# Expert weights in transfers of two tiles, staged pairs four and six in the first page buffer

## The chip, the cores and the metric

The kernel runs on one core of one Trainium2 chip. The metric is the device time of one execution in microseconds (us). One core has TensorE (PE, matrix products), VectorE (DVE), ScalarE (ACT), GpSimd (POOL) and SyncE (SP), which here issues nearly all transfers, and 16 DMA engines, which carry them.

## The reference

One step of a one-layer decoder over 256 prompt tokens and 8 sample tokens: projections, block-sparse attention over a paged cache, a short convolution, cross-attention, a layer norm, and then a mixture of 32 experts, of which each token takes 4. The expert part is what the change touches:

```python
def expert_block(args):
    xb, e = args
    gu = xb @ w_gate_up[e] + b_gate_up[e]          # (1024) @ (1024 x 2048)
    g, u = jnp.split(gu, 2, axis=-1)
    g = jnp.minimum(g, SWIGLU_LIMIT)
    u = jnp.clip(u, -SWIGLU_LIMIT, SWIGLU_LIMIT)
    hid = (u + 1.0) * g * jax.nn.sigmoid(SWIGLU_ALPHA * g)
    return hid @ w_down[e] + b_down[e]             # (1024) @ (1024 x 1024)
...
y = layernorm(alpha * x1 + sum over a token's 4 experts of weight * expert(x1))
```

All is float32. One expert has 8 MiB of gate/up weights and 4 MiB of down weights; all 32 are read once, 384 MiB in all.

## The kernel before

The first third of the span is attention and routing. Then the experts come in order, e = 0 to 31. Tokens are gathered into blocks of 32 rows; an expert with up to 32 tokens has one block, one with more has two, three or four, and there are 51 blocks for these inputs.

The weights of an expert are cut into tiles of 1 MiB (128 partitions x 2048 numbers): eight gate/up tiles, called t0 to t7 here (k in the code), and four down tiles. Each has a fixed home: `gate_up_w` holds the eight, `down_w` the four. Besides, `staged` lies in the first page buffer (`RA`, "pages_a" in the trace), which attention no longer needs; it has room for three more tiles (`STAGED`): t0, t1 and t2 of the next expert land there, and POOL copies each to its home once the home is free (`stage_in` and `gu_used` are waited for).

PE works on one block so: the bias (L934), then t0, t1, t2 (`gate_up_tile`, L943), then the turning of the hidden rows of the block before (`turn_hidden`, L969), t3, the four down tiles for the block before (`down`, L992), then t4 to t7. In two blocks of four the tokens of later blocks are gathered between t4 and t5 and turned after t5 (L915 to L927); in one of four, `add_quad` (L1004) stands after t5. After t7, VectorE and ScalarE make the block's hidden rows (`hidden`, L1952 to L1959), which the turning in the next block waits for.

SP issues all weight transfers into one queue, in program order, and each with its wait: a homed gate/up tile waits until PE has used the tile before it in that home in the *last* block of the expert before (`gu_used`), a down tile likewise (`dn_used`), a staged tile until POOL has emptied its place. The order for an expert e is: three staged tiles, t3 to t7, four down tiles. Because down(e-1) runs inside the first block of expert e, after t3, the down tiles of e can be asked only then.

Named below: expert 6 (three blocks, behind expert 5 with four), 16 and 23 (three blocks each); in the trace, their last blocks start at 535.5, 840.3 and 1058.7 us.

## Time and profile before

| | us |
|---|---|
| median of 3 runs | 1324.04 (1320.74 to 1330.34) |
| the profiled execution, its own time | 1330.0 |
| its span, first to last instruction | 1328.3 |
| PE busy in it | 1026.0 |
| all transfers | 499.13 MB, mean 376 GB/s over the span |
| packets of the SP queue | 66336 |

The span is one execution; it lies at the upper end of the three runs. A busy time says how long an engine had work, not that the work set the end. The rows that tell what waits for what stand below.

### The profile page before, as it was taken

The numbers are of one execution on the slowest core, as the hardware profiler recorded it, in microseconds if no ns is written. First come the engines' busy times: TensorE is split into PE (matmuls) and PEld (weight loads), VectorE is DVE, ScalarE is ACT, GpSimd is POOL, SyncE is SP. The second block draws the span as 40 slices with busy tenths as digits, with TensorE's granted clock in tenths as the row PEclk, the third lists the DMA queues.
The fourth block names the chain that finished last, engine by engine and source line by source line (L and its number), as shares of the span: only waits on it lengthen the run. The fifth ranks groups of instructions, "written<-read, shape, count | busy, mean of one in ns | idle before, by whom it ended". The sixth has DMA issues, their size and how long they took to land.

```text
span 1328.3 us, 20414 instructions
## 1 busy us (share of the span) xinstructions
PE 1026.0 (77%) x7278; PEld 399.1 (30%) x7279; DVE 558.8 (42%) x952; ACT 229.0 (17%) x504; POOL 326.0 (25%) x228
## 2 busy tenths in 40 slices
PE   7997678986995899855466559966779975958956
PEld 5775343433331233211012113221212321222313
DVE  1699775438441445521112114522415451234414
ACT  1212352222211111200000101100111110101112
POOL 2576731204611110112221111111112102221110
PEclk9999588987997999977777769977989997889979
DMA  9986889898999949699999999899999989999992
GB/s 362 398 316 248 340 331 330 356 370 338 396 422 422 422 185 363 274 422 421 422 422 422 422 422 422 324 411 422 421 422 422 386 343 423 421 422 422 422 422 100
DMA packets 72404, 499.13 MB, mean 376 GB/s; under 512 B 7357, under 2 KB 7930, under 8 KB 19034
## 3 DMA queue, kind: packets, MB, share of 16 engines
q1 hardware_dynamic: 66336, 429.88, 79.1%
q0 software_dynamic: 4688, 67.26, 12.7%
q10 hardware_dynamic: 1354, 1.65, 0.3%
q8 instruction: 16, 0.26, 0.1%
q14 instruction: 10, 0.08, 0.0%
HBM read 496.06 MB, written 2.71 MB: 375 GB/s over the span
## 4 chain that ended last, share of the span: by engine, by line
DMA 41%; PE 36%; DVE 8%; POOL 6%; issue 5%; SPq 3%; ACT 1%; POOLq 0%; ACTq 0%; DVEq 0%
DMA pages_a<-in_w_gate_up 28%; PE bank L943 12%; PE bank L992 10%; DMA down_w<-in_w_down 7%; POOL gate_up_w L1521 3%; DMA gate_up_w<-in_w_gate_up 2%; DVE down_w L1583 2%; PE bank L727 2%; PE bank L816 2%; SPq L530 1%; PE bank L1004 1%; DMA pages_b<-in_cache_k,page_row 1%; PE bank L969 1%; PE bank L599 1%; DMA pages_b<-in_cache_v,page_row 1%
## 5 line engine op out<-in xcount | busy, mean ns | idle before, releaser
L943 PE MATMUL bank<-gate_up_w,pages_b 128*32 128x512 f32 x3264 | 446.5, 655 | 214.5 <-POOL gate_up_w L1521 208.4
L1521 POOL COPY gate_up_w<-pages_a 128x2048 f32<-128x2048 f32 x90 | 171.4, 1910 | 763.4 <-DMA pages_a<-in_w_gate_up 632.2
L1927 DVE TENSOR_TENSOR pages_b<-bank,work 32x512 f32<-32x512 f32 x100 | 68.4, 684 | 471.2 <-ACT work L1290 469.5
L943 PEld LDWEIGHTS bank<-gate_up_w,pages_b 128*32 128x32 f32 x3264 | 90.1, 114 | 456.2 <-POOL gate_up_w L1521 283.1
L992 PE MATMUL bank<-down_w,pages_b 128*32 128x512 f32 x1632 | 188.3, 594 | 12.2 <-DMA down_w<-in_w_down 12.2
L1290 ACT ACTIVATE work<-bank 32x512 f32<-32x512 f32 x100 | 58.8, 588 | 225.5 <-PE bank L992 224.3
L992 PEld LDWEIGHTS bank<-down_w,pages_b 128*32 128x32 f32 x1632 | 50.7, 110 | 145.6 <-issue 115.1
L1284 ACT ACTIVATE pages_b<-bank 128x256 f32<-128x256 f32 x51 | 19.5, 383 | 376.5 <-PE bank L969 376.5
L1952 DVE TENSOR_SCALAR pages_b<-bank 128x256 f32<-128x256 f32 x51 | 21.6, 424 | 143.4 <-PE bank L943 143.4
L599 PE MATMUL bank<-x_cols,gate_up_w 128*128 128x264 f32 x256 | 61.0, 400 | 0.6 <-ACT x_cols L1128 0.6
L599 PEld LDWEIGHTS bank<-x_cols,gate_up_w 128*128 128x128 f32 x256 | 49.9, 197 | 13.1 <-issue 2.3
L1295 ACT ACTIVATE pages_b<-pages_b 128x256 f32<-128x256 f32 x51 | 21.2, 417 | 177.7 <-DVE pages_b L1952 177.7
L1583 DVE TENSOR_REDUCE down_w<-pages_b 128x32 f32<-128x2048 f32 x20 | 45.3, 2280 | 2.4 <-POOL pages_b L1420 2.2
L1004 PE MATMUL bank<-pages_b 128*128 128x264 f32 x192 | 45.9, 393 | 0.0
L1420 POOL TENSOR_TENSOR pages_b<-pages_b,gate_up_w 128x2048 f32<-128x2048 f32 x8 | 36.1, 4527 | 33.7 <-ACT gate_up_w L1134 25.1
L1577 DVE TENSOR_TENSOR pages_b<-pages_b,bank 128x2048 f32<-128x2048 f32 x12 | 27.4, 2279 | 38.9 <-ACT gate_up_w L1134 25.9
L1935 DVE TENSOR_TENSOR pages_b<-pages_b,bank 128x264 f32<-128x264 f32 x96 | 41.2, 430 | 4.9 <-PE bank L1004 3.6
L1004 PEld LDWEIGHTS bank<-pages_b 128*128 128x128 f32 x192 | 35.3, 189 | 15.7 <-issue 10.1
L727 PE MATMUL bank<-gate_up_w,x_cols 128*128 128x512 f32 x64 | 31.0, 640 | 3.5 <-DVE x_cols L1773 3.5
L915 PE MATMUL bank<-x_cols,pages_b 128*64 128x512 bf16 x200 | 31.5, 395 | 2.3 <-POOLq L1512 2.3
L969 PEld LDWEIGHTS bank<-consts,pages_b 128*128 128x128 f32 x102 | 16.1, 206 | 55.1 <-issue 28.7
L1956 DVE SCALAR_TENSOR_TENSOR pages_b<-pages_b 128x256 f32<-128x256 f32 x51 | 29.2, 573 | 5.7
(370 smaller groups left out, 1060.8 us busy)
## 6 DMA issues: line engine op xcount, KB each, us to landing
gate_up_w<-in_w_gate_up SPq DMA_DIRECT2D x166, 1024.0 KB, 15.3
down_w<-in_w_down SPq DMA_DIRECT2D x128, 1024.0 KB, 10.8
pages_a<-in_w_gate_up SPq DMA_DIRECT2D x90, 1024.0 KB, 16.3
gate_up_w<-in_w_in SPq DMA_DIRECT2D x4, 2048.0 KB, 18.8
gate_up_w<-in_w_out SPq DMA_DIRECT2D x1, 4096.0 KB, 18.3
pages_a<-in_w_in SPq DMA_DIRECT2D x1, 2048.0 KB, 25.8
pages_a<-in_w_mem_kv SPq DMA_DIRECT2D x1, 2048.0 KB, 27.7
down_w<-in_cache_mem_v SPq DMA_DIRECT2D x1, 2048.0 KB, 16.7
```

The lines of the kernel that those rows point to most:

```text
L599: last = pe.matmul(out[:, 0:T], w, x_cols[:, k, :], start=(k == 0), stop=(k == KC - 1))
L727: last = pe.matmul(banks[half][0:rows, :], o_cols[:, j, c * PARTS:c * PARTS + rows], w_o[:, j, half * HALF:(half + 1) * HALF], start=(j == ...
L915: pe.matmul(p_gather[half * PAIR:(half + 1) * PAIR, :], slot_hot_b[:, c, :], x_pieces[c][piece][:, half * HALF:(half + 1) * HALF], start=( ...
L943: last = pe.matmul(p_gu[side][g * SLOTS:(g + 1) * SLOTS, :], xg_t[:, k % 4, k // 4, side * SLOTS:(side + 1) * SLOTS], gate_up_w[:, k, :].r ...
L992: last = pe.matmul(p_down[at_row:at_row + SLOTS, :], hid_t[:, r, k, :], down_rows[:, k, r, h * HALF:(h + 1) * HALF], start=(k == 0), stop= ...
L1004: pe.matmul(bank[5 + u % 3][:, 0:T], quad_rows[:, u * PARTS:(u + 1) * PARTS], slot_weight_t, start=True, stop=True).then_inc(sum_ready, 1)
L1290: act.activation(down_part[h * PAIR:h * PAIR + SLOTS, :], bank[1][h * PAIR + SLOTS:(h + 1) * PAIR, :], ACT.Copy)\
L1420: pool.tensor_tensor(pages, pages, q_wide[b % 4].unsqueeze(1).broadcast_to([PARTS, 4, AW]), ALU.mult)\
L1521: pool.tensor_copy(gate_up_w[:, k, :], staged[:, k, :]).then_inc(gu_in[k], 16)
L1583: last = dve.tensor_reduce(scores[:, 4 * q:4 * q + 4, b * HEADS:(b + 1) * HEADS], page_quarter(b, q).rearrange("p (g h d) -> p g h d", g=4 ...
L1927: dve.tensor_tensor(quad_rows[block * SLOTS:(block + 1) * SLOTS, h * HALF:(h + 1) * HALF], bank[1][h * PAIR:h * PAIR + SLOTS, :], down_par ...
L1935: dve.tensor_tensor(expert_sum[:, u, :], expert_sum[:, u, :], bank[5 + u % 3][:, 0:T], ALU.add)\
```

## The change

A transfer is now 2 MiB: a pair of tiles, and one row of a partition is 16 KiB in one piece, where it was 8 KiB. For that, tile k of the gate/up weights holds other rows of the matrix (row 256j + 2p + r for pair j, partition p, r = 0 or 1), the turned tokens are taken with the same stride, and the down weights are laid out in pairs before the launch (`down_pairs`). Expert 0 is still loaded by single tiles of 8 KiB rows.

`STAGED` is 4: now t4 to t7 of the next expert (pairs 2 and 3) land in the page buffer and are copied by POOL, in two copies of twice the size, and t0 to t3 (pairs 0 and 1) go straight to their home. The order in SP's loop is: both staged pairs of expert e+1, both down pairs of e, both homed pairs of e+1. A homed pair waits until both tiles of its home were used by the last block of e. PE's order of work is as it was; it waits once for each pair. The gain and bias of the last layer norm, which lay in the end of the first page buffer, move to `gate_up_w[:, 4]` and are loaded at the very end.

```diff
-    STAGED = 3
+    STAGED = 4
+    HOMED = KC - STAGED
...
-            def load_expert(e, first):
-
-                last = sp.value_load(last_block[0:1, bass.ds(e - 1, 1)], min_val=0, max_val=MAX_BLOCKS - 1)
-                for k in range(first, KC):
-                    sp.wait_ge(gu_used, last * KC + (k + 1))
-                    sp.dma_start(gate_up_w[:, k, :],
-                                 gu_k[bass.ds(e, 1), :, k, :].rearrange("a p n -> (a p) n")).then_inc(gu_in[k], 16)
-                for k in range(DK):
-                    sp.wait_ge(dn_used, last * DK + (k + 1))
-                    sp.dma_start(down_tiles[:, k, :],
-                                 dn_k[bass.ds(e, 1), :, k, :].rearrange("a p n -> (a p) n")).then_inc(dn_in[k], 16)
-
-            load_expert(1, 0)
-            with sp.Fori(2, E) as e:
-                for k in range(STAGED):
-                    sp.wait_ge(gu_in[k], e * 16)
-                    sp.dma_start(staged[:, k, :],
-                                 gu_k[bass.ds(e, 1), :, k, :].rearrange("a p n -> (a p) n")).then_inc(stage_in[k], 16)
-                load_expert(e, STAGED)
+            gu_next = w_gate_up[0, 1:E].rearrange("e (j p r) n -> e p j (r n)", p=PARTS, r=2)
+
+            def load_next_homed(e, pairs_j):
+
+                last = last_of(e)
+                for j in pairs_j:
+                    sp.wait_ge(gu_used, last * KC + (2 * j + 2))
+                    sp.dma_start(gate_up_w[:, 2 * j:2 * j + 2, :].rearrange("p r n -> p (r n)"),
+                                 gu_next[bass.ds(e, 1), :, j, :].rearrange("a p n -> (a p) n")).then_inc(gu_in[j], 16)
+
+            def load_next_staged(e):
+
+                for j in range(HOMED // 2, KC // 2):
+                    at_pair = 2 * j - HOMED
+                    sp.wait_ge(gu_in[j], e * 16 + 32)
+                    sp.dma_start(staged[:, at_pair:at_pair + 2, :].rearrange("p r n -> p (r n)"),
+                                 gu_next[bass.ds(e, 1), :, j, :].rearrange("a p n -> (a p) n")).then_inc(stage_in[at_pair // 2], 16)
+
+            def load_downs(e):
+
+                last = last_of(e - 1)
+                for j in range(DK // 2):
+                    sp.wait_ge(dn_used, last * DK + (2 * j + 2))
...
+            load_next_homed(0, range(KC // 2))
+            with sp.Fori(1, E - 1) as e:
+                load_next_staged(e)
+                load_downs(e)
+                load_next_homed(e, range(HOMED // 2))
+            load_downs(E - 1)
...
-                pe.wait_ge(gu_in[k], e * 16 + 16)
+                if k % 2 == 0:
+                    pe.wait_ge(gu_in[k // 2], e * 16 + 32)
...
+                for j in range(HOMED // 2, KC // 2):
+                    at_pair = 2 * j - HOMED
+                    pool.wait_ge(stage_in[at_pair // 2], e * 16 - 16)
+                    pool.wait_ge(gu_used, last * KC + (2 * j + 2))
+                    pool.tensor_copy(gate_up_w[:, 2 * j:2 * j + 2, :], staged[:, at_pair:at_pair + 2, :]).then_inc(gu_in[j], 16)
...
+            sp.wait_ge(gu_used, last_no * KC + 5)
+            sp.dma_start(ln2_gain, ln2_g[0][None, :].broadcast_to([PARTS, D])).then_inc(ln2_in, 16)
```

SP's loop over the experts before: the transfers of one expert, with what each waits for (gate_up_in is `gu_in`, gate_up_tiles_used is `gu_used`, down_tiles_used is `dn_used`).

```order
L530 ISA [waits gate_up_in0]
L530 DMA pages_a<-in_w_gate_up 128x2048
...
L519 ISA [waits gate_up_tiles_used]
L519 DMA gate_up_w<-in_w_gate_up 128x2048
...
L523 ISA [waits down_tiles_used]
L523 DMA down_w<-in_w_down 128x2048
...
L527 COMPARE_AND_BRANCH
```

The homed tiles (L519) stand between the staged ones and the downs. The same loop after the change:

```order
L534 ISA [waits gate_up_in2]
L534 DMA pages_a<-in_w_gate_up 128x4096
L534 ISA [waits gate_up_in3]
...
L542 ISA [waits down_tiles_used]
L542 DMA down_w<-in_w_down 128x4096
...
L526 ISA [waits gate_up_tiles_used]
L526 DMA gate_up_w<-in_w_gate_up 128x4096
...
L546 COMPARE_AND_BRANCH
```

The homed pairs (L526) now come last in the round, behind the downs of the expert before. PE within a block before, each line the first matmul of a step with its wait:

```order
L943 MATMUL bank<-gate_up_w,pages_b 32x512 [waits gate_up_in2]
...
L969 MATMUL bank<-consts,pages_b 128x128 [waits hidden]
...
L943 MATMUL bank<-gate_up_w,pages_b 32x512 [waits gate_up_in3]
...
L992 MATMUL bank<-down_w,pages_b 32x512 [waits down_in0]
...
L943 MATMUL bank<-gate_up_w,pages_b 32x512 [waits gate_up_in4]
...
L943 MATMUL bank<-gate_up_w,pages_b 32x512 [waits gate_up_in7]
```

The tile that SP asks for last, number 7, is the last that PE takes. The same stretch after the change, where a number is that of a pair:

```order
L966 MATMUL bank<-gate_up_w,pages_b 32x512 [waits gate_up_in1]
...
L992 MATMUL bank<-consts,pages_b 128x128 [waits hidden]
...
L1016 MATMUL bank<-down_w,pages_b 32x512 [waits down_in0]
...
L1016 MATMUL bank<-down_w,pages_b 32x512 [waits down_in1]
...
L966 MATMUL bank<-gate_up_w,pages_b 32x512 [waits gate_up_in2]
...
L966 MATMUL bank<-gate_up_w,pages_b 32x512 [waits gate_up_in3]
```

The pair that SP asks for last is now pair 1, t2 and t3; the turning, t3, the downs and t4 to t7 stand behind it.

## Rows read from the trace of the kernel before

**Rows 1.** The page: busy engines, and DMA in 40 slices.

```profile
PE 1026.0 (77%) x7278; PEld 399.1 (30%) x7279; DVE 558.8 (42%) x952; ACT 229.0 (17%) x504; POOL 326.0 (25%) x228
...
DMA  9986889898999949699999999899999989999992
```

**Rows 2.** The page: the chain that ended last, by line.

```profile
DMA pages_a<-in_w_gate_up 28%; PE bank L943 12%; PE bank L992 10%; DMA down_w<-in_w_down 7%; POOL gate_up_w L1521 3%; DMA gate_up_w<-in_w_gate_up 2%; DVE down_w L1583 2%; PE bank L727 2%; PE bank L816 2%; SPq L530 1%; PE bank L1004 1%; DMA pages_b<-in_cache_k,page_row 1%; PE bank L969 1%; PE bank L599 1%; DMA pages_b<-in_cache_v,page_row 1%
```

**Rows 3.** Windows: us; PE, PEld, DVE, ACT, POOL busy; PE clock, DMA share, GB/s.

```profile
262.00:268.00 6.00, 6.00 (x37) 3.75 (x34) 0.75 (x1) 1.54 (x1) 1.48 (x2) 1.00 1.01 431
482.00:498.00 16.00, 15.33 (x144) 4.74 (x140) 10.07 (x19) 3.05 (x7) 4.00 (x3) 1.00 0.00 0
496.00:500.00 4.00, 3.78 (x34) 1.38 (x38) 3.93 (x5) 0.38 (x1) 3.76 (x2) 1.00 0.23 47
500.00:504.00 4.00, 4.00 (x38) 1.25 (x34) 3.49 (x4) 1.49 (x3) 0.00 (x0) 1.00 0.72 264
521.00:530.00 9.00, 9.00 (x90) 2.79 (x82) 2.19 (x7) 1.01 (x3) 0.00 (x0) 1.00 1.01 429
600.00:640.00 40.00, 23.54 (x166) 5.73 (x170) 5.38 (x12) 3.61 (x8) 11.30 (x6) 0.73 1.01 421
840.00:848.00 8.00, 7.33 (x74) 2.29 (x66) 7.26 (x8) 0.80 (x2) 5.76 (x3) 1.00 0.41 164
1058.00:1066.00 8.00, 7.33 (x74) 2.28 (x66) 6.83 (x8) 0.80 (x2) 5.76 (x3) 1.00 0.31 113
```

**Rows 4.** Timeline of SP: start us, us, what it asks for.

```profile
497.92 9.69 SPq L519 DMA_DIRECT2D gate_up_w<-in_w_gate_up  x5
...
845.63 9.69 SPq L519 DMA_DIRECT2D gate_up_w<-in_w_gate_up  x5
```

**Rows 5.** Timeline of PE in a one-block expert, with idle time before.

```profile
631.75 1.94 PE L943 MATMUL bank<-gate_up_w,pages_b 128*32 128x512 f32 x8 [12.14 <-POOL gate_up_w L1521]
...
647.05 1.06 PE L943 MATMUL bank<-gate_up_w,pages_b 128*32 128x512 f32 x8 [1.42 <-DMA gate_up_w<-in_w_gate_up]
...
661.59 1.93 PE L943 MATMUL bank<-gate_up_w,pages_b 128*32 128x512 f32 x8 [13.26 <-POOL gate_up_w L1521]
```

**Rows 6.** Timeline of PE in blocks that wait for no weights.

```profile
492.57 0.40 PE L934 MATMUL bank<-work,small 96*32 96x512 bf16 x4
492.79 2.76 PE L943 MATMUL bank<-gate_up_w,pages_b 128*32 128x512 f32 x24
496.22 0.50 PE L969 MATMUL bank<-consts,pages_b 128*128 128x128 f32 x2 [0.67 <-DVE pages_b L1959]
496.65 1.07 PE L943 MATMUL bank<-gate_up_w,pages_b 128*32 128x512 f32 x8
497.54 3.62 PE L992 MATMUL bank<-down_w,pages_b 128*32 128x512 f32 x32
500.97 1.04 PE L943 MATMUL bank<-gate_up_w,pages_b 128*32 128x512 f32 x8
...
504.57 0.66 PE L927 MATMUL bank<-consts,pages_b 128*128 128x128 f32 x4
...
506.90 0.40 PE L934 MATMUL bank<-work,small 96*32 96x512 bf16 x4
...
516.39 3.83 PE L1004 MATMUL bank<-pages_b 128*128 128x264 f32 x16
```

**Rows 7.** Timeline where a Pool copy and VectorE meet.

```profile
494.00 5.76 POOL L1521 COPY gate_up_w<-pages_a 128x2048 f32<-128x2048 f32 x3 [39.64 <-PE bank L943]
...
494.15 2.02 DVE L1959 TENSOR_TENSOR pages_b<-pages_b 128x256 f32<-128x256 f32 x1
...
856.18 0.42 DVE L1959 TENSOR_TENSOR pages_b<-pages_b 128x256 f32<-128x256 f32 x1
```

**Rows 8.** Timeline of PE at the end.

```profile
1292.94 1.07 PE L943 MATMUL bank<-gate_up_w,pages_b 128*32 128x512 f32 x8 [1.11 <-DMA gate_up_w<-in_w_gate_up]
...
1303.76 4.02 PE L992 MATMUL bank<-down_w,pages_b 128*32 128x512 f32 x32
```

More of the change, by code:

```diff
@@ L376, in layer_kernel @@
         ring_in = [[sem("ring_a_low_in"), sem("ring_a_high_in")], [sem("ring_b_low_in"), sem("ring_b_high_in")]]
-        gu_in = [sem(f"gate_up_in{k}") for k in range(KC)]
-        stage_in, STAGE_IN = (w_q_in, w_k_in, w_v_in)[0:STAGED], 16
-        dn_in = [sem(f"down_in{k}") for k in range(DK)]
+        gu_in = [sem(f"gate_up_in{k}") for k in range(KC // 2)]
+        stage_in = [sem(f"staged_pair_in{j}") for j in range(STAGED // 2)]
+        dn_in = [sem(f"down_in{k}") for k in range(DK // 2)]
         dve_n, pool_n = Counter(sem("dve_step")), Counter(sem("pool_step"))
@@ L1517, in _ @@
                 last = pool.value_load(last_block[0:1, bass.ds(e - 1, 1)], min_val=0, max_val=MAX_BLOCKS - 1)
-                for k in range(STAGED):
-                    pool.wait_ge(stage_in[k], e * 16 + (STAGE_IN - 16))
-                    pool.wait_ge(gu_used, last * KC + (k + 1))
-                    pool.tensor_copy(gate_up_w[:, k, :], staged[:, k, :]).then_inc(gu_in[k], 16)
+                for j in range(HOMED // 2, KC // 2):
[3 more added lines that the diff above has]
+                    pool.tensor_copy(gate_up_w[:, 2 * j:2 * j + 2, :], staged[:, at_pair:at_pair + 2, :]).then_inc(gu_in[j], 16)
             pool.wait_ge(ln2_in, 32)
@@ L2068, with down_pairs @@
         'w_gate_up', 'b_gate_up', 'w_down', 'b_down', 'ln2_g', 'ln2_b']
+def down_pairs(w):
+    layers, experts, rows, cols = w.shape
+    w = w.reshape(layers, experts, 2, 2, PARTS, 2, cols).transpose(0, 1, 2, 4, 3, 5, 6)
+    return w.reshape(layers, experts, 2, PARTS, 4 * cols)
 def kernel(**inputs):
```

34 lines of the change are left out of this document (22 added, 12 removed).

## The prediction

> **What bounds the kernel now.** Read first the page: PE is busy 77% of the span, and the transfer engines have a 9 in most of the 40 slices [rows 1]. The chain that ended last says which of the two counts: 28% of it is transfers into the page buffer, 7% down weights, 22% PE in its two weight products [rows 2]. Where weights flow without a gap, the rate is 421 GB/s, as from 600 to 640 us [rows 3]; one tile of 1,048,576 bytes then takes 2.49 us, an expert of twelve 29.8 us. PE needs less for an expert of one block and waits some 12 to 13 us in each [rows 5]; for one of two it needs about as much; for one of three or four more, and then the queue runs dry: 0 GB/s from 482 to 498 us, 164 and 113 GB/s around 844 and 1062 us [rows 3]. Those pauses end when SP may ask for t3, which waits for the last block of a long expert: the asks at 497.92 and 845.63 [rows 4] come just behind t3 of the blocks that start at 492.57 [rows 6] and 840.3.
>
> So the time is a sum of two kinds of stretches. Where the queue is full, it is tiles times 2.49 us. Between the landing of a long expert's last gate/up tile and the ask that restarts the queue, it is PE's work. A change pays if tiles get cheaper, if fewer tiles or an earlier ask follow a pause, or if PE can start its long stretch sooner after the last landing.
>
> **The rate.** All of experts 1 to 31 is 372 tiles. Some 45 of them travel while PE sets the pace (31 between the landing of expert 4's last gate/up tile and the ask in the last block of expert 6: its downs, two experts, the next staged three; four downs and three staged tiles at each of the two later pauses), so 327 are on the path: 327 x 2.49 = 814 us. Rows of 16 KiB from the weights are not in the trace, but the page cache is read in such rows: 431 GB/s between 262 and 268 us [rows 3]. Against it, rows of 8 KiB also reach 429 GB/s in the ten us after a pause (521 to 530 us) [rows 3], and fall to 421 in a long stream. So the long stream of 16 KiB rows lies between 421 (the fall comes back whole) and 431; I take the middle, 426, which saves 814 x (1 - 421/426) = 9.6 us. The ends are 0 and 18.9 us.
>
> The width of a row has a price in the Trainium skill too: "DMA: Bandwidth & Descriptors", section "Bandwidth" (why small descriptors are slow), gives each packet a fixed 3 cycles beside one for each 32 bytes. An estimate from it: 259 cycles for 8 KiB, 515 for 16 KiB, 0.6% less for the same bytes, 4.7 us of the 814. The cache rows allow more than that; by the page alone the sum below would end 4.9 us later.
>
> **PE's work behind the last landing.** Before, the last tile to land is t7, and PE has one tile left: it waited 1.42 us for it and was done 1.06 us later [rows 5]. After, the last is the pair t2, t3, and behind it stand t2, the turning, t3, four downs and t4 to t7. A block that waits for no weights gives their length [rows 6]: it runs from 492.57 to 506.90, 14.33 us; without the bias, t0 and t1 (2.0 us) and without its wait of 0.67 us, 11.6 us remain. That block has a gather: from t4's start at 500.97 to 506.90 are 5.93 us, four tiles at 0.92 (2.76 for three) are 3.7, so gather and turning take 2.2. A quarter of the blocks has none (9.4 us), and a quarter has the sums instead (3.83 us, so 13.2). The mean is 11.4. The staged four are long there, but PE takes tiles in order. So each long stretch of PE starts 11.4 - 1.0 = 10.4 us later after the same number of tiles. The granted clock is 0.73 on the mean in such a stretch [rows 3], so PE is at 1.2 GHz for part of it: behind a wait of 12 us a tile takes 1.94 us, 15 us later 1.06 [rows 5]. That could add 3 us; a block without a gather takes 2 off.
>
> **The restart.** The first homed pair is asked behind t1 of the last block and not behind t3. In the block from 492.57, t1 ends at 494.6; with the 0.4 us that lay between t3's end (497.54) and the ask at 497.92 [rows 4, 6], the ask is at 495.0: 2.9 us earlier. One more tile (four, not three) is landed by then: 2.5 us less to bring. Against this, the second round of the staged pairs now waits behind POOL. Pair 2 can be copied only when t5 of the last block is used (504.57), and its copy takes two of the present 1.92 us (5.76 for three [rows 7]), so SP asks for the following pair 2 at about 508.8; the two homed pairs, asked at 495.0, are through some 12.5 us later, at 507.5 (10 us of data, and 2.5 until they flow at the full rate: behind the ask at 497.92 the windows to 500 and 504 show 47 and 264 GB/s [rows 3], 1.24 MB in 6.1 us, a loss of 3.1 us, of which some belongs to asks one by one). A gap of 1 to 2.5 us; without a gather t5 is earlier and there is none. I take 1.5.
>
> One long expert therefore costs 10.4 - 2.9 - 2.5 + 1.5 = 6.5 us. Three such stretches decide (experts 4 to 6 as one, 16, 23): **+19.5 us**.
>
> **POOL's longer copies.** When VectorE's product of two arrays in SBUF meets a Pool copy it is held: 2.02 us for the step at 494.15, against 0.42 when free (856.18), and PE waits 0.67 us for it [rows 6, 7]. It ended with the first copy of the row of three. Two readings: the hold lasts one copy of 1.9 us whatever is queued, then nothing changes; or it lasts the whole instruction, now 3.8 us. With copies behind t5 and t7 the second lies right on the hidden rows of the last block. Then PE waits about 2.1 us more at each hand-over that PE paces (4 to 5, 5 to 6): +4. The Trainium skill, "SBUF — State Buffer", on the shared port pair, says that it is an exclusive lock "held for the full instruction"; the end at the copy's end agrees, so I take **+4** (ends 0 and 4).
>
> **Two-block experts.** Here the question is whether the queue holds. After the last homed pair of e lands, both staged pairs of e+1 and both downs of e follow, 19.9 us. The next homed pair is asked after 11.4 us, the bias and two tiles of the second block, 13.8 us; with the sums and the lower clock 19 or 20. Seven such experts lie in full stretches; I take **+4** in all (0 to 12). The downs of e need the down product of e-1: t2, turning, t3, two downs, about 5.5 us at 2.4 GHz and 9 at 1.2, before the 9.9 us of staged pairs are through. That holds, narrowly.
>
> **Start and end.** Expert 1 is asked behind t1 and not t0: **+1**. The moved gain and bias free 2.5 us of the queue early, where block 0 waited for no weights: 0. Turning the tokens with a stride may cost what the hidden rows' turning costs (0.50 us for two against 0.66 for four [rows 6]), 0.3 us in each of some five gathers that PE paces: under 2, taken as 0. At the end, before, down ran at 1303.76, 10.8 us after t7 began, its tiles long landed [rows 8]. After, t7 comes 10.4 us later for the same bytes; the last downs are asked 5.5 to 8 us behind the last pair and land some 20 us behind it, just before PE's down at 22; the gain and bias, 1 MiB, land 3 us later, still before VectorE needs them. **+10.4**.
>
> **Sum.** 19.5 + 4 + 4 + 1 + 10.4 - 9.6 = +29.3 us. On the profiled execution's own 1330.0 (span 1328.3, 1.7 around it) that is 1359.3; the median of the runs is 6 lower, and there it gives **1353.3 us**. With every bound good (rate 18.9, PE's rest 2 us shorter in four places, no two-block loss, no hold) it is +4 (19.5 - 8 + 1 + 10.4 - 18.9); I keep the bounds from adding up that far and say +10 to +48 for this case, 1334 to 1372.
>
> **Rivals.**
> *The wide rows bring no rate.* Either they are cut to 8 KiB, or the fall to 421 comes back: +39, 1363 us. For it: the 429 after a pause shows that row size isn't what holds the stream. Against it: 431 in the cache reads.
> *The queue runs dry in every expert.* If PE at 1.2 GHz reaches the second down later than 9.9 us behind the landing, each of 25 experts loses 1 to 2 us: +30 more, 1384 us. For it: the margin is only 1 to 4 us. Against it: PE's clock is back some 5 us after it starts (1.94 against 1.06) [rows 5], and it starts with t0, 5 us before the last pair.
> *Faster: PE's rest is hidden.* The extra tile, the earlier ask and the wider rows count, and the 10.4 us at the long experts don't, because the queue no longer empties there. Then it is 3 x (-5.4) - 9.6 + 10.4 = -15, 1309 us. It decides at one point: the queue must last, 19.9 us, until the next homed pair is asked. For three blocks that ask comes 11.4 + 14.3 + 2.4 = 28 us after the last landing, so the queue empties, by 8 us. It needs a block under 7 us, and none in the trace is under 11.
> *The halves cancel within 1%.* A rate near 431 and short rests everywhere.
>
> **How the numbers follow.** Chances: forecast 0.60, no rate 0.18, dry queue 0.07, faster 0.08, within 1% 0.07. A difference under 1% (13 us) can hardly be told from none here. The range 1334 to 1372 holds the first two and leaves out 0.2. Of the forecast's own case about 0.04 lies within 1%. So faster 0.08, same 0.11, slower 0.81.
>
> **What would show it.** In the profile after: transfers at 426 GB/s in the full stretches (421: no gain from the rows). PE in one-block experts waiting for pairs 0 and 1 by DMA, with t4 to t7 free of waits. Pauses of the queue at the same three places, each as long or longer, and a short second one behind them. VectorE's L1959 held up to 3.8 us. The last t7 some 10 us later relative to the last landing of gate/up. The prediction falls if the pauses vanish, or if PE finds pairs 0 and 1 landed while t4 to t7 are late.

## The result and the profile after

The changed kernel takes 1370.26 us (median of 4 runs, 1355.04 to 1372.26) against 1323.12 for the kernel before (4 runs, 1320.74 to 1330.34): 1.032 times as long, with a 95% interval of 1.024 to 1.041. The profiled execution took 1371.6 us with a span of 1369.9, 41.6 more than the profiled execution of before. The forecast was 1353.3, in 1334 to 1372: the direction and the range hold, the latter by 2 us, and the loss was forecast too small, 29 us against 42 to 47.

The page of the changed kernel, its chain by engine and by line, and its groups (busy us, mean ns, idle us before and what ended it):

```profile
PE 41%; DMA 40%; DVE 11%; issue 4%; SPq 2%; POOL 1%; ACT 1%; ACTq 0%; DVEq 0%; POOLq 0%
DMA gate_up_w<-in_w_gate_up 27%; PE bank L966 14%; PE bank L1016 12%; DMA down_w<-in_w_down 11%; DVE pages_b L1984 2%; DVE down_w L1608 2%; PE bank L748 2%; PE bank L837 1%; PE bank L992 1%; DVE pages_b L1981 1%; PE bank L1028 1%; PE bank L620 1%; DMA pages_b<-in_cache_v,page_row 1%; DMA pages_a<-in_cache_k,page_row 1%; PE bank L936 1%
...
L966 PE MATMUL bank<-gate_up_w,pages_b 128*32 128x512 f32 x3264 | 448.8, 665 | 208.3 <-DMA gate_up_w<-in_w_gate_up 208.3
L1546 POOL COPY gate_up_w<-pages_a 128x4096 f32<-128x4096 f32 x60 | 218.7, 3664 | 751.1 <-PE bank L966 751.1
...
L1016 PE MATMUL bank<-down_w,pages_b 128*32 128x512 f32 x1632 | 200.7, 630 | 24.4 <-DMA down_w<-in_w_down 24.4
...
L1984 DVE TENSOR_TENSOR pages_b<-pages_b 128x256 f32<-128x256 f32 x51 | 87.9, 1724 | 1.7
...
L992 PE MATMUL bank<-consts,pages_b 128*128 128x128 f32 x102 | 28.5, 367 | 25.9 <-DVE pages_b L1984 25.8
```

PE now waits for homed landings (L966, by DMA), where before the chain ran through the page buffer and POOL's copy [rows 2]. POOL's copy of a pair takes 3.66 us, where three copies of a tile took 5.76 [rows 7]. VectorE's last product (L1984) takes 1.72 us on the mean, and PE waits 25.9 us in all for it at the turning (L992). The same two groups of the kernel before:

```profile
L1959 DVE TENSOR_TENSOR pages_b<-pages_b 128x256 f32<-128x256 f32 x51 | 29.8, 585 | 1.8
...
L969 PE MATMUL bank<-consts,pages_b 128*128 128x128 f32 x102 | 27.7, 357 | 2.7 <-DVE pages_b L1959 2.7
```

Windows of the changed kernel, columns as in [rows 3]:

```profile
500.00:520.00 20.00, 20.00 (x185) 6.20 (x174) 10.49 (x21) 3.69 (x8) 0.00 (x0) 1.00 0.35 131
...
540.00:560.00 20.00, 20.00 (x176) 6.91 (x178) 8.25 (x21) 3.72 (x9) 0.00 (x0) 1.00 0.36 144
...
640.00:680.00 40.00, 18.50 (x152) 5.31 (x148) 18.88 (x23) 4.08 (x9) 14.67 (x4) 0.78 1.00 428
860.00:880.00 20.00, 20.00 (x188) 6.50 (x184) 8.95 (x17) 4.82 (x10) 4.18 (x2) 1.00 0.53 210
968.00:972.00 4.00, 4.00 (x44) 0.95 (x36) 2.42 (x4) 0.69 (x2) 4.00 (x2) 1.00 0.63 205
972.00:976.00 4.00, 1.59 (x18) 0.62 (x17) 3.97 (x4) 0.38 (x1) 2.33 (x1) 1.00 0.82 324
1080.00:1100.00 20.00, 18.77 (x176) 5.75 (x172) 10.00 (x21) 3.05 (x7) 0.00 (x0) 1.00 0.42 164
```

A full stretch runs at 428 GB/s (421 in [rows 3]). The three pauses of before are there and longer: by the packet records the queue is empty for 22.6 and 12.4 us around expert 6, and for 8.9 and 8.8 us at 16 and 23, where it was 17.4, 7.6, 3.7 and 3.7. And there is a fourth kind that before did not have: at 968 to 976 us, behind expert 19 with two blocks, 205 and 324 GB/s. Timelines of SP, PE, POOL and VectorE of the changed kernel, one fence an engine: SP at the pause of expert 6, then around 970 us; PE in a one-block expert, then around 970 us; POOL and VectorE around 970 us:

```profile
512.18 2.62 SPq L526 DMA_DIRECT2D gate_up_w<-in_w_gate_up  x2
525.13 4.04 SPq L534 DMA_DIRECT2D pages_a<-in_w_gate_up  x2
...
970.79 4.04 SPq L534 DMA_DIRECT2D pages_a<-in_w_gate_up  x2
```

```profile
690.24 1.94 PE L966 MATMUL bank<-gate_up_w,pages_b 128*32 128x512 f32 x8 [1.25 <-DMA gate_up_w<-in_w_gate_up]
692.10 0.70 PE L992 MATMUL bank<-consts,pages_b 128*128 128x128 f32 x2
...
697.36 1.03 PE L966 MATMUL bank<-gate_up_w,pages_b 128*32 128x512 f32 x8
...
961.42 1.92 PE L1016 MATMUL bank<-down_w,pages_b 128*32 128x512 f32 x16 [2.51 <-DMA down_w<-in_w_down]
...
965.77 1.06 PE L966 MATMUL bank<-gate_up_w,pages_b 128*32 128x512 f32 x8
...
974.66 0.50 PE L992 MATMUL bank<-consts,pages_b 128*128 128x128 f32 x2 [2.41 <-DVE pages_b L1984]
```

```profile
967.00 7.34 POOL L1546 COPY gate_up_w<-pages_a 128x4096 f32<-128x4096 f32 x2 [36.58 <-PE bank L966]
981.48 3.60 POOL L1546 COPY gate_up_w<-pages_a 128x4096 f32<-128x4096 f32 x1 [7.14 <-PE bank L966]
```

```profile
970.91 3.70 DVE L1984 TENSOR_TENSOR pages_b<-pages_b 128x256 f32<-128x256 f32 x1
...
981.99 3.54 DVE L1960 TENSOR_TENSOR pages_b<-pages_b,bank 128x264 f32<-128x264 f32 x8 [0.31 <-PE bank L1028]
```

At 967.00 POOL may at last copy the pairs of expert 20, behind t5 of expert 19's second block (PE's line of 965.77). SP's ask for the next staged pair waits until the first copy ends and goes out at 970.79; the last homed pair of expert 20 lands at 971.14: the queue has nothing left. VectorE's product is held for 3.70 us by the second copy, and PE waits 2.41 us for it.

Where the 41.6 us arise shows best in the landings. The time (us, from the landing records of the traces) at which the last homed gate/up transfer of an expert is in, ahead of it the start of the first expert block in PE (block 0), behind it the end of the span and the mean step from one expert to the next over the one-block experts 9 to 14; E names the experiments below:

```
expert  block 0      2       5       8      16      18      23      25      31 |    end  | step 9-14
before    317.4   375.2   464.7   587.3   826.0   895.4  1044.4  1113.9  1292.9 |  1328.3 | 29.84
after     314.2   371.2   467.4   602.1   837.1   912.1  1063.6  1140.2  1324.8 |  1369.9 | 29.37
E1        315.0   372.3   468.8   604.3   843.2   919.4  1071.6  1146.9  1334.4 |  1379.3 | 29.82
E2        315.0   371.3   463.4   594.5   837.8   910.3  1061.0  1136.0  1316.4 |  1360.1 | 30.22
E3        311.7   368.1   462.2   599.0   833.9   907.4  1059.7  1133.4  1319.1 |  1366.3 | 29.36
E4        318.3   374.9   465.7   599.6   834.6   909.2  1062.2  1136.7  1322.7 |  1366.4 | 29.37
E6        315.4   372.6   469.3   595.7   840.9   911.4  1070.2  1140.5  1329.5 |  1367.2 | 30.65
E7        315.8   373.6   470.0   600.6   846.9   919.8  1080.8  1152.3  1343.5 |  1384.3 | 30.77
E8        317.3   374.3   467.9   601.5   836.4   912.4  1062.5  1138.5  1319.7 |  1357.7 | 29.36
E9        315.1   373.3   464.0   588.6   828.5   898.6  1049.7  1119.4  1298.3 |  1334.8 | 29.87
E10       312.7   370.6   461.8   586.3   822.4   891.9  1040.3  1109.8  1287.0 |  1323.2 | 29.52
E11       318.2   376.0   464.7   588.4   825.5   893.7  1041.7  1110.6  1288.2 |  1324.6 | 29.65
```

After against before, column by column: 4.0 ahead at expert 2; then 6.7 lost to expert 5 (two-block experts 1, 2, 4), 12.1 at the long experts 5 and 6, 3.7 won from 8 to 16 by the rate, 5.6 lost at 16, 2.4 from 18 to 23 (19, 21, 22 have two blocks), 7.2 at 23, 5.6 from 25 to 31 (26, 28, 29), and 9.7 behind the last landing. Together 41.6. Of the 4.0 ahead at expert 2, 3.1 stand at block 0 already. The changed kernel and the variants of it below, alike up to there, start it anywhere from 311.7 to 327.6 us, so this is scatter; counted from block 0, the loss is 44.7. Experts 15 and 22 have two blocks too, and what they cost can't be told from the long experts 16 and 23 behind them.

### The profile page after: what moved, and what is told of

It is laid out like the page before. It is cut to its first block, busy times and chain, and to the rows that moved or that the text cites. A ratio compares the mean times of both kernels' runs of the same rounds, so it can differ in the third digit from the quotient of the medians.

```text
span 1369.9 us, 19746 instructions
## 1 busy us (share of the span) xinstructions
PE 1043.6 (76%) x7278; PEld 411.4 (30%) x7279; DVE 632.8 (46%) x952; ACT 228.8 (17%) x504; POOL 373.3 (27%) x198
## 4 chain that ended last, share of the span: by engine, by line
PE 41%; DMA 40%; DVE 11%; issue 4%; SPq 2%; POOL 1%; ACT 1%; ACTq 0%; DVEq 0%; POOLq 0%
DMA gate_up_w<-in_w_gate_up 27%; PE bank L966 14%; PE bank L1016 12%; DMA down_w<-in_w_down 11%; DVE pages_b L1984 2%; DVE down_w L1608 2%; PE bank L748 2%; PE bank L837 1%; PE bank L992 1%; DVE pages_b L1981 1%; PE bank L1028 1%; PE bank L620 1%; DMA pages_b<-in_cache_v,page_row 1%; DMA pages_a<-in_cache_k,page_row 1%; PE bank L936 1%
## 5 line engine op out<-in xcount | busy, mean ns | idle before, releaser
L966 PE MATMUL bank<-gate_up_w,pages_b 128*32 128x512 f32 x3264 | 448.8, 665 | 208.3 <-DMA gate_up_w<-in_w_gate_up 208.3
L1546 POOL COPY gate_up_w<-pages_a 128x4096 f32<-128x4096 f32 x60 | 218.7, 3664 | 751.1 <-PE bank L966 751.1
L966 PEld LDWEIGHTS bank<-gate_up_w,pages_b 128*32 128x32 f32 x3264 | 94.2, 116 | 441.4 <-DMA gate_up_w<-in_w_gate_up 253.9
L1016 PE MATMUL bank<-down_w,pages_b 128*32 128x512 f32 x1632 | 200.7, 630 | 24.4 <-DMA down_w<-in_w_down 24.4
L1016 PEld LDWEIGHTS bank<-down_w,pages_b 128*32 128x32 f32 x1632 | 54.3, 118 | 171.2 <-issue 130.2
L1984 DVE TENSOR_TENSOR pages_b<-pages_b 128x256 f32<-128x256 f32 x51 | 87.9, 1724 | 1.7
L620 PE MATMUL bank<-x_cols,gate_up_w 128*128 128x264 f32 x256 | 64.4, 416 | 0.6 <-ACT x_cols L1152 0.6
L1981 DVE SCALAR_TENSOR_TENSOR pages_b<-pages_b 128x256 f32<-128x256 f32 x51 | 57.8, 1133 | 5.7
L992 PE MATMUL bank<-consts,pages_b 128*128 128x128 f32 x102 | 28.5, 367 | 25.9 <-DVE pages_b L1984 25.8
L1444 POOL TENSOR_TENSOR pages_b<-pages_b,gate_up_w 128x2048 f32<-128x2048 f32 x8 | 36.1, 4532 | 34.2 <-ACT gate_up_w L1158 25.2
L992 PEld LDWEIGHTS bank<-consts,pages_b 128*128 128x128 f32 x102 | 16.1, 207 | 79.3 <-DVE pages_b L1984 55.1
## 6 DMA issues: line engine op xcount, KB each, us to landing
gate_up_w<-in_w_gate_up SPq DMA_DIRECT2D x8, 1024.0 KB, 11.5
```

The lines of the kernel that those rows point to most:

```text
L620: last = pe.matmul(out[:, 0:T], w, x_cols[:, k, :], start=(k == 0), stop=(k == KC - 1))
L966: last = pe.matmul(p_gu[side][g * SLOTS:(g + 1) * SLOTS, :], xg_t[:, k % 4, k // 4, side * SLOTS:(side + 1) * SLOTS], gate_up_w[:, k, :].r ...
L992: last = pe.transpose(p_hid_t[:, r * PARTS:(r + 1) * PARTS], hid.rearrange("p (c r) -> p r c", r=2)[:, r, :], ident[:, :])
L1016: last = pe.matmul(p_down[at_row:at_row + SLOTS, :], hid_t[:, r, k, :], down_rows[:, k, r, h * HALF:(h + 1) * HALF], start=(k == 0), stop= ...
L1546: pool.tensor_copy(gate_up_w[:, 2 * j:2 * j + 2, :], staged[:, at_pair:at_pair + 2, :]).then_inc(gu_in[j], 16)
L1981: dve.scalar_tensor_tensor(up_v, up_v, 1.0, gate_v, ALU.add, ALU.mult).then_inc(up_ready, 1)
```

## Experiments

**E1: one tile a transfer.** All else as in the change; each pair is asked as two transfers:

```diff
-                    sp.dma_start(gate_up_w[:, 2 * j:2 * j + 2, :].rearrange("p r n -> p (r n)"), ...)
+                    for r in range(2):
+                        sp.dma_start(gate_up_w[:, 2 * j + r, :], ...)
...
```

> The changed kernel with each pair asked as two transfers of one tile (rows of 8 KiB); order, copies and waits as in the change. If the width of the rows gives the rate that the landings show (an expert in 29.38 us against 29.84 where the queue is full, 0.039 us a tile), some 327 tiles bring back 12.8 us: 1370 + 13 = 1383 us, with 421 GB/s in full stretches. If the rate comes from the order and not from the rows, the time stays at 1370 and the full stretches at 428 GB/s.

Measured: 1378.62 us, 1.0425 of before (1.038 to 1.047), 8.4 above the changed kernel, though the intervals of the two overlap; the steps are what decides: 29.82 us, with 422 GB/s from 640 to 700 us. The rate comes from the rows: 0.45 us an expert, and 9.6 us at the last landing (1334.4 against 1324.8).

**E2: Pool's copies tile by tile**, each already behind the use of its own tile:

```diff
-                    pool.wait_ge(gu_used, last * KC + (2 * j + 2))
-                    pool.tensor_copy(gate_up_w[:, 2 * j:2 * j + 2, :], staged[:, at_pair:at_pair + 2, :]).then_inc(gu_in[j], 16)
+                    for r in range(2):
+                        pool.wait_ge(gu_used, last * KC + (2 * j + 1 + r))
+                        pool.tensor_copy(gate_up_w[:, 2 * j + r, :], staged[:, at_pair + r, :]).then_inc(gu_in[j], 8)
```

> The changed kernel with Pool's copy of a pair made as two copies of one tile, the first of them already behind the first tile's use. Theory A (order of landing against order of use: 11 us of PE's work stand behind the last landing, whatever Pool does) lets only the hold and part of the second gap shrink: 3 to 10 us less, 1360 to 1367. Theory B (Pool's long copies hold VectorE and keep SP's next staged pair waiting at every expert of two blocks) wants PE's waits at the hidden turning (25.9 us) under 8, the steps at two-block experts back under 30 us, and 20 us or more off the time: 1350 or less.

Measured: 1360.75 us, 1.027 (1.023 to 1.031), 9.5 less than the change (the intervals overlap; the spans of the two profiled executions differ by 9.7). PE's waits at the turning fell from 25.9 to 8.4 us, and by expert 8 it was 7.6 us ahead of the change. Theory A's 1360 to 1367 came, theory B's 1350 did not: the pauses at the long experts stayed (8.5 us lost from 5 to 8, 12.1 in the change), and in experts 11 to 16 it lost some 1.4 us each, which the change doesn't: the downs were asked 6.1 us behind a homed landing there instead of 5.8, and some of the 16 DMA engines, which ran 1.4 us and then 2.7 to 3.0 us ahead of the last, found an empty queue (by the packet records, 10 of the 16 were at work on the mean from 691.0 to 691.5 us). PE's turning, SP's ask and two windows of E2 at such a place:

```profile
L992 PE MATMUL bank<-consts,pages_b 128*128 128x128 f32 x102 | 27.7, 357 | 8.4 <-DVE pages_b L1985 8.4
...
690.08 2.05 SPq L542 DMA_DIRECT2D down_w<-in_w_down  x2
...
688.00:692.00 4.00, 4.00 (x44) 1.06 (x36) 0.00 (x0) 0.34 (x1) 0.00 (x0) 1.00 1.00 365
692.00:696.00 4.00, 4.00 (x38) 1.58 (x34) 1.37 (x2) 1.65 (x4) 2.66 (x2) 1.00 0.90 377
```

**E3: the hold alone.** Copies as in the change, but the gate's rows and their sigmoid stand in PSUM, so that neither of VectorE's products reads two arrays in SBUF:

```diff
-        gate_v, up_v, sig_v, hid = part_b(QUARTER), part_b(QUARTER), part_b(QUARTER), part_b(QUARTER)
+        part_b(QUARTER), part_b(QUARTER)
+        up_v, hid = part_b(QUARTER), part_b(QUARTER)
+        gate_v = sig_v = bank[3][:, QUARTER:HALF]
...
-                act.wait_ge(g_ready, n + 1)
+                act.wait_ge(up_ready, n + 1)
                 act.activation(sig_v, gate_v, ACT.Sigmoid, scale=SW_ALPHA).then_inc(sg_ready, 1)
```

> The changed kernel with only VectorE's hidden rows altered: the gate's rows and their sigmoid stand in PSUM instead of SBUF (ScalarE turns them in place behind the first product, some 0.45 us later than before), so that neither of the two products has both operands in SBUF. In the trace of the change, the sums whose second operand is in PSUM run at 0.44 us each right under a Pool copy, while the products of two SBUF arrays are held up to 3.7 us. Copies, asks and PE's order stay as in the change. If the hold is what Pool's longer copies cost, the two products fall from means of 1133 and 1724 ns to some 450, PE's waits at the turning from 25.9 us to under 5, and the time by 10 to 20 us: 1355 (1350 to 1360). If the staged pairs that wait behind the copies cost it, the waits vanish, too, but the time stays within 5 us of 1370. If a PSUM operand doesn't free VectorE, the means stay.

Groups of E3's lines view and an ask of SP's:

```profile
L1018 PE MATMUL bank<-down_w,pages_b 128*32 128x512 f32 x1632 | 196.9, 618 | 37.6 <-DMA down_w<-in_w_down 37.6
L994 PE MATMUL bank<-consts,pages_b 128*128 128x128 f32 x102 | 27.4, 353 | 0.3 <-DVE pages_b L1986 0.3
L1983 DVE SCALAR_TENSOR_TENSOR pages_b<-pages_b,bank 128x256 f32<-128x256 f32 x51 | 21.5, 421 | 5.7
L1986 DVE TENSOR_TENSOR pages_b<-pages_b,bank 128x256 f32<-128x256 f32 x51 | 21.5, 421 | 25.7 <-ACT bank L1321 25.7
...
967.47 3.85 SPq L536 DMA_DIRECT2D pages_a<-in_w_gate_up  x2
```

The hold is gone: 421 ns for both products, 0.3 us of PE's waits. The time is 1367.71 us, 1.0325 (1.029 to 1.036): 2.6 less than the change, within the scatter of both: the second of the three cases. So the hold is real and nearly hidden: PE comes 2.4 us earlier to work that the queue then keeps waiting, and its waits for the downs (L1018) are 37.6 us where the change has 24.4. At expert 21 the step is even 33.4 us (31.8 in the change): the staged pair is still asked behind the copy, at 967.47, and the last homed pair has landed at 966.21 already.

**E4: the downs of expert 1 first**, at the start only:

```diff
             load_next_homed(0, range(KC // 2))
-            with sp.Fori(1, E - 1) as e:
+            load_downs(1)
+            load_next_staged(1)
+            load_next_homed(1, range(HOMED // 2))
+            with sp.Fori(2, E - 1) as e:
                 load_next_staged(e)
```

> The changed kernel with only the downs of expert 1 asked ahead of the staged pairs of expert 2. In the profile of the change, PE waits 5.8 and 1.3 us for these downs in the second block of expert 1. If that wait is what the experts 2 to 4 lose (steps of 33 us at experts 3 and 4), the last landing of expert 4 comes 4 to 6 us earlier than 437.3 and the end moves by as much, 1366. If they lose it to Pool's copies and to PE's lateness, that landing stays within 1 us of 437.3.

One execution: 1368.16 us. PE's waits of 5.8 and 1.3 us went, and expert 4's last pair landed at 436.4 instead of 437.3, which would be the second case. But this execution came to its first block 4.1 us later than that of the change (318.29 against 314.23), ahead of everything that the edit touches. Counted from block 0, expert 4 is in after 118.1 us instead of 123.1, and the steps to experts 3 and 4 are 29.8 and 31.7 us instead of 33.2 and 32.9. So it is the first case: PE's wait for these downs cost some 5 us, as far as one execution tells. PE's block 0 and its down product in the second block of expert 1, of the change, then of E4:

```profile
314.23 0.62 PE L956 MATMUL bank<-work,small 96*32 96x512 bf16 x4 [0.52 <-issue]
...
356.58 3.64 PE L1016 MATMUL bank<-down_w,pages_b 128*32 128x512 f32 x16 [5.76 <-DMA down_w<-in_w_down]
```

```profile
318.29 0.62 PE L959 MATMUL bank<-work,small 96*32 96x512 bf16 x4 [0.52 <-issue]
...
354.66 3.62 PE L1019 MATMUL bank<-down_w,pages_b 128*32 128x512 f32 x32
```

**E5: the downs of every expert ahead of the staged pairs**, PE's order as in the change:

```diff
-                load_next_staged(e)
                 load_downs(e)
+                load_next_staged(e)
                 load_next_homed(e, range(HOMED // 2))
```

> The changed kernel with the downs of e asked ahead of the staged pairs of e+1, all else as in the change. The downs wait for PE's down product in the first block of e, whose end comes some 6 us behind the last homed landing, and another 2.5 us pass until they flow. If the ask behind PE's work is what empties the queue, each of 30 experts loses some 8 us, less what the long experts lose today: 1371 + 30 x 8 - 20 = 1590 us (1540 to 1630). If the place of the downs in the queue doesn't matter, 1371.

One execution: 1562.07 us, 37.7 us a step, 8.3 more than with the downs behind. With t0 to t3 homed, the downs cannot stand where before had them.

**The choice of pairs undone**, with the downs behind the staged pairs:

```diff
-                for j in range(HOMED // 2, KC // 2):
-                    at_pair = 2 * j - HOMED
+                for j in range(STAGED // 2):
+                    at_pair = 2 * j
...
-                load_next_homed(e, range(HOMED // 2))
+                load_next_homed(e, range(STAGED // 2, KC // 2))
```

> The changed kernel with only the choice of pairs undone: pairs 0 and 1 are staged and copied, pairs 2 and 3 land in place as the last of a round; the downs stay behind the staged pairs. Theory A: PE's rest behind the last landing falls from 11 to some 2 us, but the downs of e now land 15 and 20 us behind the last gate/up pair of e, and a second block wants them after 7; the homed pairs are asked behind them. An expert of two or more blocks (14 of them) then loses some 8 us against the 10.4 won in four places: 1371 - 42 + 100 = 1430 us (1390 to 1450). Theory B (Pool's copies are what costs): the copies are as long as in the change and the time stays within 1% of 1370.

One execution: 1455.68 us, a little over the range. One-block steps are 29.37 us; the steps behind a two-block expert are 38.6 (to expert 16), 39.3 (20) and 39.8 (27), some 10 us longer. Either half of the reordering alone is far worse than both.

**E6: both undone**, the same and the downs first: before's order, with pairs.

> As the kernel with the first pairs staged, and the downs asked ahead of the staged pairs, so the order of before with pairs in place of tiles and four tiles staged. Theory A: what is landed last is used last again; the rate saves 12.8 us, the restart comes two tiles later than before (4.5 us) with one tile less to bring (2.5 us) at three long experts: 1323 - 13 + 6 = 1316 us (1306 to 1326). Theory B: Pool's copies of 3.7 us stand behind t1 and t3 of the last block, right on the hidden rows, so PE's waits at the hidden turning stay at 25 us or grow and the time stays above 1340.

Measured: 1368.97 us, 1.035 (1.032 to 1.038). Theory A's sum failed by 53 us, though both of its parts came: from 5 to 8, 16 to 18 and 23 to 25 it stays 3.8, 1.1 and 0.8 us behind before's pace (the change 12.1, 5.6, 7.2), and 37.7 us follow the last landing (45.1 in the change, 35.4 before). Theory B fails too: PE does not wait for the hidden rows at all. New is a dry moment in every expert, 30.65 us a step. SP and windows of E6, one-block expert 9, whose last pair lands at 626.52:

```profile
625.02 2.05 SPq L542 DMA_DIRECT2D down_w<-in_w_down  x2
```

```profile
624.00:628.00 4.00, 4.00 (x39) 1.15 (x33) 0.74 (x2) 1.18 (x2) 0.00 (x0) 1.00 0.80 254
628.00:632.00 4.00, 4.00 (x38) 1.52 (x38) 0.62 (x1) 0.98 (x2) 0.00 (x0) 1.00 1.01 430
```

The downs wait for PE's down product, which waits for the copy of pair 1; only four homed tiles, 9.8 us, cover that. The ask comes 1.5 us ahead of the queue's end; before it came 6.7 ahead (asked 640.28, t7 in at 647.0):

```profile
640.28 2.90 SPq L523 DMA_DIRECT2D down_w<-in_w_down  x4
```

**E7: E6 with copies by tile** (the edit of E2).

> As the kernel with the first pairs staged and the downs first, but with Pool's copies made tile by tile. There, the downs were asked 1.5 us ahead of the last homed landing and the queue ran dry for 1.25 us in every expert of one block (30.6 us a step against 29.4). With the second half of pair 1 copied 1.9 us sooner the ask comes some 3.3 us ahead. If the ask behind PE's down product is what costs, steps return to 29.4 us and the time falls by 25 x 1.25 = 31 to some 1336 us (1322 to 1342). If four homed tiles are too short a cover in any case, or the slower steps have another cause, they stay near 30.6 and the time near 1365.

Measured: 1385.36 us, 1.0455 (1.043 to 1.048), slower still. The expectation rested on a mistake: here a copy starts when its pair has landed, not when a tile is used, so two copies end no sooner than one (3.73 us in place of 3.60), and PE waits for both. The steps stayed at 30.77. Of the 17 us more in the span, 4.2 lie from 5 to 8, 2.4 from 16 to 18 and 3.1 behind the last landing. At expert 5, t2 was taken behind an equal wait (3.5 us) in both; the granted clock then was 1.00 in E6 and 0.50 in E7, the level of 1.2 GHz, for some four us. Windows of E6, then of E7:

```profile
465.00:467.00 2.00, 2.00 (x22) 0.83 (x22) 0.34 (x2) 0.38 (x1) 0.00 (x0) 1.00 0.96 410
```

```profile
465.00:467.00 2.00, 2.00 (x10) 0.31 (x2) 0.00 (x0) 0.00 (x0) 0.00 (x0) 0.50 0.92 393
467.00:469.00 2.00, 2.00 (x13) 0.41 (x15) 0.00 (x0) 0.38 (x1) 0.00 (x0) 0.50 0.92 393
```

Why the clock differed, with the same wait ahead, no run shows.

**E8: E6 with the down product earlier**: the turning behind t0, down behind t1.

```diff
-                        if k == 1:
+                        if k == 0:
+                            turn_hidden(d)
                             e_down = pe.value_load(block_expert[0:1, bass.ds(d, 1)], min_val=0, max_val=E - 1)
-                        elif k == 2:
-                            turn_hidden(d)
-                        elif k == 3:
+                        elif k == 1:
                             down(d, e_down)
```

> As the kernel with the first pairs staged and the downs first (1369 us, 30.6 us a step), but PE turns the hidden rows behind t0 and makes the down product behind t1 instead of behind t2 and t3. In one-block experts the downs are then asked some 2.5 us earlier, 4 us ahead of the last homed landing instead of 1.5. If the lead of that ask is what the steps of 30.6 us come from, they fall to 29.4 us and the time by some 31 us, less up to 10 us that PE waits for VectorE and ScalarE at hand-overs that it paces: 1346 us (1335 to 1358). If four homed tiles or the copies slow the steps in another way, the time stays at 1365 or rises.

Measured: 1354.83 us, 1.023 (1.021 to 1.025), 14.1 less than E6. SP, the same windows and a group of E8:

```profile
626.50 2.05 SPq L542 DMA_DIRECT2D down_w<-in_w_down  x2
```

```profile
624.00:628.00 4.00, 4.00 (x40) 1.16 (x36) 0.00 (x0) 0.00 (x0) 0.89 (x1) 0.93 0.97 414
628.00:632.00 4.00, 4.00 (x41) 1.19 (x30) 1.36 (x2) 1.18 (x2) 0.00 (x0) 1.00 1.04 442
```

```profile
L992 PE MATMUL bank<-consts,pages_b 128*128 128x128 f32 x102 | 29.0, 373 | 33.1 <-DVE pages_b L1983 33.1
```

The ask now leads the landing (630.87) by 4.4 us, and the steps are 29.36: the lead of that ask is what E6 lacked. The price is higher than assumed: 33.1 us of PE's waits for the hidden rows, at 30 hand-overs, and the steps to 17 and to 24 are 46.6 us (41.2 and 41.0 in E6). Only 2.4 us of the waits lie in each of these two. Expert 16's last pair lands 4.5 us sooner than in E6, but PE starts its next block only 1.0 us sooner (845.72 against 846.73). That block of E6, then of E8:

```profile
846.73 0.40 PE L956 MATMUL bank<-work,small 96*32 96x512 bf16 x4
```

```profile
845.72 0.40 PE L956 MATMUL bank<-work,small 96*32 96x512 bf16 x4
```

**E9: before's order, wide where two tiles belong together** (t0 with t1 staged, t2, t3 alone, t4 with t5, t6 with t7, the downs).

```diff
-    STAGED = 4
+    STAGED = 3
+    UNITS = ((0, 2), (2, 1), (3, 1), (4, 2), (6, 2))
...
+                load_downs(e)
                 load_next_staged(e)
-                load_downs(e)
...
```

> The order of before (t0 to t2 staged and copied tile by tile, t3 to t7 landing in place, the downs asked ahead of the next staged tiles), with rows of 16 KiB wherever two tiles belong together: t0 with t1, t4 with t5, t6 with t7, the downs; t2 and t3 travel alone. Five tiles stand again between the last staged landing and the end of the round, so the ask for the downs comes some 6 us ahead of it, as before. If the loss of the change lies in where the last landing is used and in the margins of the queue, and the rows are pure gain, 10 of 12 tiles bring 0.039 us each: 1322 - 11 = 1311 us (1304 to 1318, the moved gain and bias may cost up to 3). If transfers of two tiles as such open gaps (an ask waits for two tiles to be free), it is 1322 or more.

Measured: 1336.00 us, 1.010 (1.008 to 1.012), over the 1311. PE can begin t0 only when the whole pair is in and copied (637.56 where before began at 631.75), so the downs are asked at 646.26, 2.1 us ahead of the landing at 648.32, and steps vary from 29.4 to 30.5.

```profile
637.56 5.35 PE L974 MATMUL bank<-gate_up_w,pages_b 128*32 128x512 f32 x24 [13.68 <-POOL gate_up_w L1555]
...
646.26 2.04 SPq L549 DMA_DIRECT2D down_w<-in_w_down  x2
```

**E10: t0 and t1 alone again**, `UNITS = ((0, 1), (1, 1), (2, 1), (3, 1), (4, 2), (6, 2))`.

> As the kernel with three staged tiles and wide rows where possible, but t0 and t1 travel, are copied and are waited for one by one again, as in before; wide are t4 with t5, t6 with t7 and the downs, 8 of 12 tiles. In the wide one the downs were asked only 2.2 us ahead of the round's last landing (6.7 in before), because PE took t0 only when both tiles of the pair had landed and were copied; its steps are 29.4 to 30.5 us. If that lead is what eats the gain of the rows, it returns to some 5.8 us, the steps are 29.5 us everywhere, and 8 x 0.039 us x 31 experts = 9.7 us are gained: 1323 - 9 = 1314 us (1308 to 1320). If the lead doesn't matter, two tiles fewer in wide rows give some 2 us more than there: 1338.

Measured: 1324.53 us, 0.9998 (0.998 to 1.0015), 11.5 less than E9 although two tiles fewer are wide, but not the 1314 expected. The lead is 5.7 us (639.58 to 645.29), the one-block steps 29.52. The gain was lost again at the long experts: from 5 to 6, 16 to 17 and 23 to 24 it falls 2.4, 2.6 and 3.0 us behind before. A reason, which E11 tests: the pair t4, t5 is asked behind t5 and the gather, and t3 alone covers 2.5 us.

```profile
639.58 2.04 SPq L549 DMA_DIRECT2D down_w<-in_w_down  x2
```

**E11: t4 and t5 alone too**, `UNITS = ((0, 1), (1, 1), (2, 1), (3, 1), (4, 1), (5, 1), (6, 2))`.

> As the kernel with t0 to t3 alone and the rest wide, but t4 and t5 alone too: wide rows only for t6 with t7 and for the downs, 6 of 12 tiles. There, in the last block of a long expert the ask for t4 and t5 waited until t5 too was used, behind the gather, while the single tile t3 covers 2.5 us; each of three long experts lost 2.4 to 3.0 us and the gain of the rows was gone (1324.5 against 1324.1). If that wait is where it went, the losses at experts 6, 17 and 24 vanish, and 6 x 0.039 us x 31 = 7.3 us remain: 1317 us (1314 to 1320). If the rows' gain is lost elsewhere, the time stays at 1324 or rises by the 2.4 us of two narrow tiles more, to 1327.

Measured: 1322.31 us, 0.9987 (0.996 to 1.001). The three losses shrank to 0.4, 0.9 and 1.0 us and steps were 29.65, so that reason holds; of the 7 us expected, 2 are seen, within the interval, and the time is above the 1314 to 1320. Where the rest is stays open: the trace of before is that of one execution, 6.9 us above its median, and the table can't tell a loss of 5 us from that. No version beats the kernel before by more than can be measured.

## Why the prediction was right, and what was mis-sized

**What bounds the kernel** held: the pauses stand at the three long experts, and PE waits by DMA for pairs 0 and 1 with t4 to t7 free of waits.

**The rate** was taken as 426 GB/s of 421 to 431, 9.6 us. It is 428: steps fall by 0.47 us, 327/12 x 0.47 = 12.8 us. E1 gives it back with the rows. The middle was low, and the rival without a rate is refuted. The estimate from the Trainium skill ("DMA: Bandwidth & Descriptors", section "Bandwidth"), 0.6%, is too small here: the steps show 1.6%.

**PE's work behind the last landing** (10.4 a stretch) is best seen at the end, where no restart is mixed in: 45.1 us from the last landing to the end against 35.4, so +9.7. E6, which undoes it, has 37.7. **The restart** came as worked out: the first homed pair is asked 2.3 us into the last block (512.18, block from 509.85) against 5.4, the staged pair waits for POOL 13 us longer and is asked at 525.13. The long experts cost 12.1, 5.6 and 7.2 us net; with the rate's 0.47 us for each of their seven steps, some 28 where 19.5 and the 4 of the hold stood. In E6, where the order is undone, the three net figures are 3.8, 1.1 and 0.8; in E8, which comes to these experts without E6's dry moments, they are 11.0, 6.6 and 6.5 again. So the order is not all of it: a first pair that must land whole and be copied leaves PE late, too. Behind the last landing of expert 16, PE's next block starts after 14.9 us in the change, 5.9 in E6, 9.3 in E8 and 2.0 before. How the loss divides between order and pairs stays open.

**The hold**, +4 of 0 to 4, is not contradicted: the mean of VectorE's last product rose from 585 to 1724 ns, as a hold for the whole instruction wants, and PE's waits at the turning from 2.7 to 25.9 us, yet taking it away entirely (E3) is worth 2.6 us, which the scatter of the runs can't tell from nothing. The rule of the Trainium skill ("SBUF — State Buffer", section "SBUF: two separate sides") names two SBUF inputs against a GpSimd operation that reads SBUF as a case of the lock; the trace agrees: 3.70 us at 970.91, 421 ns when the second operand is in PSUM.

**The two-block experts are the term that failed:** +4 of 0 to 12. In the table, 6.7, 2.4 and 5.6 us, with the rate's 0.47 for 3, 5 and 6 steps, make some 21. The step asked only whether the *homed* pair is asked in time, 19.9 us behind the last landing, and it is. It did not ask the same of the *staged* pair, though it had just done so for the long experts, nor whether the downs of an expert, which now land 20 us behind its last homed pair, are in when its second block wants them. Behind a two-block expert's last homed landing come 11 us of PE's rest and a second block. In expert 19 PE waits 2.51 us in it for a down pair (961.42), t5 is used 25.2 us behind the landing (966.83 against 941.62), a copy of 3.7 us must end, and the next ask goes out at 29.2 us, when 0.4 us are left of the round (971.14).

What the runs leave says which parts count. Over steps of 29.37 us, the stretches 2 to 5, 18 to 23 and 25 to 31 together lose 21 us in the change, 21 in E3, where VectorE is free, and 12 in E2, where POOL copies the first half of a pair a tile earlier. The stretch 2 to 5 alone loses 8.1 us in the change and 2.7 in E4, where PE finds the downs of expert 1 landed. So the late copies and the waits for the downs are shown to cost, and the hold is not. That PE's place behind the landing is the root of both follows from the order; no run changes it alone, since E6 changes the downs' lead with it and E8 PE's turning too (there the three stretches lose 14 us).

**Start**, +1: expert 2 was 4.0 us early, 3.1 of it before the first block (start at 314.23 against 317.37), which is luck of the two executions profiled. **End**, +10.4: measured 9.7.

**The sum** so errs by +17 at two-block experts and +5 at the long ones, -5 at the start and -3 to -4 at the rate. That the median stayed inside the range, 2 us below its end, with terms 22 us too small, is luck: the errors of the other sign made up for 8 to 9 of them.

**The rivals.** *Dry queue in every expert* did not come in the change, where the downs are asked 4.0 us ahead of the queue's end (696.02, staged pair in at 699.98), but its margin was as narrow as feared: in E2 and E6 it came, at 1.3 to 1.4 us an expert. The clock came back later than the prediction took it: PE starts the round at 685.35 and still needs 1.94 us for t2 at 690.24. *PE's rest hidden* did not: no block is short enough.

## What to carry to other kernels

Of a reordered queue, check every ask, not only the one whose wait was edited: how far behind the last landing does the work end that it waits for, and how much is still queued then? Here a lead of 4.0 us or more lost nothing in the one-block experts; 1.5 us (E6), or some 3.6 with engines 1.4 to 3.0 us apart (E2), cost 1.3 to 1.4 us in every round. Of two executions, compare times from a point that both have in common: the 4.1 us of block 0 hid what E4 gained. A wider transfer pays its 1.6% only where nobody waits for its first half and its ask isn't held up by the second; pairs at the start of a chain (copy, product, next ask) or at a restart cost more than they gain.
